# A decoder layer on eight cores: another order of its weight loads, convolution taps on one engine, and two small transfers issued at another place

## Chip, cores and metric

One Trainium2 chip, all eight NeuronCores, one launch. Every core computes 64 of the 512 tokens, with no exchange between cores. The metric is the time on the device of the slowest core, in microseconds (us).

## What is computed

The reference, cut to what matters (x is 512 tokens of 2048 channels, float32):

```
proj = x @ w_in                          # q, k (1024 columns each), v (1024), glu (2048)
attn = differential causal attention, 8 heads, relative bias
h    = a * sigmoid(gate)                 # glu columns, 1024 channels
h    = causal depthwise convolution of h, 31 taps, + conv_b
conv = silu(LayerNorm over channels of h)
x    = LayerNorm(alpha * x + concat(attn, conv) @ w_out)
q    = x @ wq; two top-16 searches over 128 keys per head, top 16 of their sums, 8 heads
y    = sum over 128 experts per token of g * gelu(x . u_table[e]) * v_table[e]
x    = LayerNorm(alpha * x + y)
```

## The kernel before

**Units and loads.** Weights come in loads of 1 MB (512 rows by 512 columns), and each load is two units of 256 rows. The string LOADS (line 71) is the order in which SP issues them and TensorE uses them: G is a GLU block (four blocks of eight units), K the keys (sixteen units), Q the queries of the core's own tokens, O the convolution's half of w_out, X the product of attention maps and x ("P x X"), V the values, A the attention's half of w_out, W the query weights of the retrieval. "K 6" is unit 6 of K. Each load goes to one of 16 rooms in SBUF; SP waits (lines 414 to 428) until TensorE has used the load that was in the room before. Up to load 35, a load takes the room of the load six places ahead of it.

**Exact products.** G, K and X units are "wide": ScalarE (ACT) copies the unit in a rounded format (hi, line 578, six high-half rooms of one unit each), VectorE (DVE) forms the rest (raw_low, line 1136), and TensorE makes three products of high and low halves. A K unit is 24 matmuls (lines 837 to 847, 849 to 860), a G unit 6 (lines 862 to 873). Q, O, A and W units are used as they are (own_unit, line 875). The tokens of x come transposed in five parts, each as a tail of 96 tokens (all that G and Q need) and a rest of 416 (K needs both); PARTS and PART_AT (lines 112, 113) and window_parts (line 159) say ahead of which unit a part is loaded and split in halves.

**Order of work.** Every engine has its own list, written out by hand: it goes through the units in the order of LOADS, and `then(kind, n, task)` puts a task behind unit n of a kind on that engine. The engines run their lists strictly in order and wait on semaphores. ACT's tasks stand in lines 759 to 809, TensorE's in lines 1035 to 1071, DVE's in lines 1429 to 1482. What matters around the change:

- GLU: ACT keeps a finished block (keep_glu, line 595), TensorE transposes it (line 951), ACT makes the sigmoid (line 601), DVE multiplies (glu_value, line 1179), and then the 31 taps of four channel tiles run: on DVE three tiles per instruction (conv_taps, line 1193, 128x192 elements), on GpSimd (POOL) the fourth (last_channels, line 494).
- The convolution's LayerNorm goes DVE, TensorE (conv_sums, line 968), ACT (conv_mean, conv_squares, conv_deviation, conv_swish, lines 616 to 632). conv_swish writes mixT, and TensorE's O units wait for it (line 933).
- Attention: keep_queries, turn_queries, query_blocks make the query blocks; per head there follow logits (line 974), softmax_start (line 1254), exps (line 648, which also issues the bias rows of the head two further on), map_weights, turn_maps (line 982), keep_map, map_low. POOL adds the mask to the bias rows (mask_bias, line 468). keep_keys (line 590) copies keys out of PSUM.
- Retrieval: POOL gathers the rows of u_table and v_table with 128 indirect DMAs of 1 MB each (line 521), DVE makes the dot products (line 1410), TensorE the weighted sums (line 1105).
- Two small transfers: x_own, the core's own rows (load_residual, line 684, issued by ACT behind V 0 into x1), and gb_second, gamma and beta of the last LayerNorm (line 448, issued by SP behind the last unit into gb2). x1, x1T and gb2 lie in the high-half rooms (lines 269 to 272).

## Time and profile before

| | us |
|---|---|
| median of 3 runs | 743.35 (741.94 to 743.48) |
| the profiled execution, time | 743.36 |
| its span (core 0, the slowest) | 741.6 |
| spans of the eight cores | 732.6 to 741.6 |
| TensorE, VectorE, ScalarE, GpSimd busy | 542.6, 372.9, 142.7, 205.1 |
| moved by DMA | 225.44 MB |

Times in rows are us from the start of the core's span, durations us unless marked ns. PE is TensorE's matmuls, SP the engine that issues the loads. "[3.9 <-X]" in a row is idle time of the engine just before it and what ended it. PEclk is the clock that TensorE was granted, as a share of full speed. A matmul row's duration is modelled; how long a run of matmuls takes is read from the chain, where they lie end to end.

### The profile page before, as it was taken

What the parts mean: (1) busy time and instruction counts of PE and PEld (TensorE: products, weight loads), DVE (VectorE), ACT (ScalarE), POOL (GpSimd) and SP (SyncE); (2) the same over time, 40 slices, a digit from 0 to 9 for tenths busy, and PEclk for the clock granted to TensorE, in tenths of its full rate; (3) what the DMA queues carried; (4) which work ended last, traced back from release to release, by engine and by line L of the source; (5) the groups of instructions that cost most, each with busy time, mean ns of one, the idle gap of its engine ahead of it and who ended that gap; (6) DMA issues with size and microseconds to landing.
All of it is one profiled execution on the core that took longest, in us unless ns stands there. A gap on an engine that the chain in (4) does not pass through costs nothing.

```text
span 741.6 us, 6068 instructions; the slowest of 8 cores (732.6 to 741.6 us)
## 1 busy us (share of the span) xinstructions
PE 542.6 (73%) x2174; PEld 269.9 (36%) x2174; DVE 372.9 (50%) x672; ACT 142.7 (19%) x252; POOL 205.1 (28%) x276
## 2 busy tenths in 40 slices
PE   7999979899799999985876545554555555455554
PEld 6677646578268863532221111111111111111112
DVE  3668883997440002454375753844444444444443
ACT  4566343422542111120101010100000000000001
POOL 1001960483000000126225253343333333323301
PEclk9999989999899988886675585557655575666577
DMA  8999897469697399999999999999999999999993
GB/s 246 328 330 309 265 342 239 118 213 287 230 315 271 129 283 342 341 346 340 323 344 342 342 341 325 343 340 341 345 330 333 344 342 333 336 336 343 342 329 131
DMA packets 33518, 225.44 MB, mean 304 GB/s; under 512 B 3912, under 2 KB 4936, under 8 KB 7120
## 3 DMA queue, kind: packets, MB, share of 16 engines
q0 software_dynamic: 18432, 134.23, 53.1%
q1 hardware_dynamic: 12912, 85.20, 34.7%
q10 hardware_dynamic: 2144, 5.62, 3.5%
q8 instruction: 17, 0.28, 0.1%
q14 instruction: 13, 0.11, 0.1%
HBM read 224.49 MB, written 0.54 MB: 303 GB/s over the span
## 4 chain that ended last, share of the span: by engine, by line
DMA 48%; PE 36%; DVE 6%; issue 6%; ACT 2%; POOL 1%; POOLq 0%; DVEq 0%; ACTq 0%
DMA raw<-peer_u,idx 40%; PE psum L881 7%; PE psum L845 7%; PE psum L907 6%; PE psum L858 5%; DMA raw<-weights 4%; DMA raw<-peer_v,idx 3%; PE psum L871 3%; PE psum L1003 2%; PE psum L925 2%; POOL raw L521 1%; DVE junk L1410 1%; PE psum L980 1%; PE psum L990 1%; DVE raw_low L1136 1%
## 5 line engine op out<-in xcount | busy, mean ns | idle before, releaser
L1105 PE MATMUL psum<-raw,spread 128*64 128x512 f32 x512 | 206.1, 952 | 158.3 <-DMA raw<-peer_v,idx 134.8
L1410 DVE SCALAR_TENSOR_TENSOR junk<-raw,x 128x2048 f32<-128x2048 f32 x64 | 146.7, 2292 | 177.5 <-DMA raw<-peer_u,idx 177.5
L1105 PEld LDWEIGHTS psum<-raw,spread 128*64 128x64 f32 x512 | 50.2, 193 | 313.4 <-DVE spread L1419 177.8
L521 POOL DMA_INDIRECT raw<-peer_u,idx x64 | 61.3, 957 | 252.1 <-DVE junk L1410 221.4
L1136 DVE TENSOR_TENSOR raw_low<-raw,hi 128x1024 fp32r<-128x1024 f32 x56 | 69.7, 1283 | 45.1 <-ACT hi L578 45.0
L822 ACT ACTIVATE gelu<-dots 128x1 f32<-128x1 f32 x64 | 12.6, 202 | 345.7 <-DVE junk L1410 345.7
L521 POOL DMA_INDIRECT raw<-peer_v,idx x64 | 70.5, 1101 | 19.5 <-issue 19.2
L578 ACT ACTIVATE hi<-raw 128x1024 fp32r<-128x1024 f32 x56 | 56.8, 1055 | 45.3 <-DMA raw<-weights 36.6
L845 PE MATMUL psum<-actT,hi 128*128 128x512 f32 x128 | 43.3, 421 | 8.7 <-DVE raw_low L1136 5.1
L858 PE MATMUL psum<-actT,hi 128*128 128x512 f32 x128 | 41.9, 409 | 0.3 <-DVE raw_low L1136 0.3
L871 PE MATMUL psum<-hi,actT 128*94 128x512 f32 x128 | 40.0, 393 | 1.0 <-DVE raw_low L1136 1.0
L881 PE MATMUL psum<-raw,mixT 128*64 128x512 f32 x128 | 35.4, 707 | 5.5 <-ACT mixT L631 4.8
L508 POOL TENSOR_TENSOR conv_pr<-conv_in,pars 128x64 f32<-128x64 f32 x62 | 29.8, 480 | 30.5 <-DVE conv_in L1188 30.5
L881 PE MATMUL psum<-raw,x1T 128*64 128x512 f32 x128 | 36.6, 731 | 0.0
L472 POOL TENSOR_TENSOR bias_t<-bias_t,pars 128x512 f32<-128x512 f32 x8 | 12.7, 1593 | 84.6 <-DMA bias_t<-bias_rows 84.6
L479 POOL TENSOR_TENSOR x<-x,gb 64x512 f32<-64x512 f32 x1 | 1.6, 1576 | 110.9 <-ACT x L709 110.9
L845 PEld LDWEIGHTS psum<-actT,hi 128*128 128x128 f32 x128 | 25.7, 205 | 15.7 <-DVE raw_low L1136 6.5
L1419 DVE TENSOR_SCALAR spread<-pair_sum,gelu,gate 128x64 f32<-128x64 f32 x64 | 20.4, 328 | 16.5 <-ACT gelu L822 16.5
L858 PEld LDWEIGHTS psum<-actT,hi 128*128 128x128 f32 x128 | 23.8, 188 | 9.0 <-issue 3.2
L845 PE MATMUL psum<-actT,raw_low 128*128 128x512 f32 x64 | 26.6, 416 | 0.0
L510 POOL TENSOR_TENSOR conv_y<-conv_pr,conv_y 128x64 f32<-128x64 f32 x60 | 25.2, 420 | 4.7
L1216 DVE TENSOR_TENSOR conv_y<-conv_pr,conv_y 128x192 f32<-128x192 f32 x60 | 25.7, 429 | 0.0
(180 smaller groups left out, 604.0 us busy)
## 6 DMA issues: line engine op xcount, KB each, us to landing
raw<-weights SPq DMA_DIRECT2D x71, 1024.0 KB, 14.4
raw<-x_loads SPq DMA_DIRECT2D x4, 1024.0 KB, 11.0
x_rest<-x_restT SPq DMA_DIRECT2D x3, 832.0 KB, 16.9
bias_t<-bias_rows ACTq DMA_DIRECT2D x16, 128.0 KB, 7.0
raw<-weights SPq DMA_DIRECT2D x2, 512.0 KB, 8.8
gb<-gb_first ACTq DMA_DIRECT2D x1, 1024.0 KB, 19.3
keysT<-keys_t ACTq DMA_DIRECT2D x1, 1024.0 KB, 10.8
raw<-peer_u,idx POOLq DMA_INDIRECT x64, 22.2
```

What stands on the lines that cost most here:

```text
L508: taps(nc.gpsimd.tensor_tensor(product, conv_in[:, ct, tap:tap + OWN], of_channel(tap), ALU.mult))
L521: nc.gpsimd.indirect_dma_start(row_buffer(slots[s]), None, table[0], bass.IndirectOffsetOnAxis(idx[:, j:j + 1], 0)).then_inc(arrived[s], 16)
L578: nc.scalar.activation(hi[:, n % HI_SLOTS, :, :], unit_raw(u), ACT.Copy).then_inc(unit_hi, 1)
L845: last = nc.tensor.matmul(psum[:, K_BANKS[c], :], w[wi][:, kk, c * P:(c + 1) * P], actT[:, kt, ai, :], start=(kt == 0 and n == 0), stop=(k ...
L858: last = nc.tensor.matmul(psum[:, K_BANKS[2 * pair + c], :], w[wi][:, kk, c * P:(c + 1) * P], actT[:, kt, ai, :], start=(kt == 0 and n == ...
L871: last = nc.tensor.matmul(psum[0:CONV_T, GLU_BANKS[b], :], actT[:, kt, ai, T - CONV_T:T], w[wi][:, kk, :], start=(kt == 0 and n == 0), sto ...
L881: last = nc.tensor.matmul(psum[kk * OWN:(kk + 1) * OWN, bank, :], lhs(kt0 + kk), w[:, kk, :], start=first, stop=end)
L907: last = nc.tensor.matmul(psum[:, bank, :], wide[wi], (pT_hi, pT_lo)[ai][:, kk, :], start=(kk == 0 and m == 0), stop=(kk == LK - 1 and m = ...
L1105: last = nc.tensor.matmul(psum[h * OWN:(h + 1) * OWN, ACC[b], :], spread[:, j % SPREADS, :], row_buffer(v_slots[j % len(v_slots)])[:, (2 * ...
L1136: nc.vector.tensor_tensor(unit_low(u), unit_raw(u), hi[:, wide_before(u) % HI_SLOTS, :, :].bitcast(F32), ALU.subtract).then_inc(unit_lo, 1)
L1216: conv(nc.vector.tensor_tensor(conv_y[:, half, :], products(tap), conv_y[:, half, :] if tap else of_channel(TAPS), ALU.add))
L1410: nc.vector.scalar_tensor_tensor(junk[:, j % 2, :], row_buffer(u_slots[s]), 1.0, x1[:, :], ALU.mult, ALU.mult, accum_out=dots[:, j:j + 1]) ...
```

## The change

LOADS has two GLU blocks (eight loads) in front, then the first K load; of the rest, GLU stands nearer to the front and K later. Tails of x are loaded with G units alone and rests with K units alone. POOL has no taps any more; DVE's tap instructions take four tiles (128x256). The task lists are set anew. x1 and gb2 lie in high-half rooms 2, 3 and 4, 5; x_own is issued by ACT once X 3 is used, gb_second by ACT once X 5 is used. The diff, cut to its core:

```diff
-CONV_DVE = 3
-LOADS = ("KGGGGG" * 2 + "KGG" + "GQ" * 4 + "K" + "QQKQQKKK" + "O" * 5 + "XOXXX"
+LOADS = ("G" * 8 + "KGGG" + "KGGQQG" + "KGGQQ" + "K" + "KQQKQQKK" + "O" * 5 + "XOXXX"
-PART_AT = {("K", 0): 0, ("K", 1): 1, ("G", 2): 2, ("G", 4): 3, ("G", 6): 4, ("K", 2): 2, ("K", 4): 3, ("K", 6): 4}
+PART_AT = {(kind, n): i for kind in "GK" for i, n in enumerate((0, 1, 2, 4, 6))}
-    if i is not None and (kind == "G" or n < 2):
+    if i is not None and kind == "G":
         tail(i)
-    x1, e_ = place("x1", [P, D], F32, HI)[0::2]
-    x1T, e_ = place("x1T", [P, KT, OWN], F32, e_)[0::2]
-    gb2, e_ = place("gb2", [P, 2, HALF], F32, e_)[0::2]
+    x1T = place("x1T", [P, KT, OWN], F32, HI)[0]
+    x1 = place("x1", [P, D], F32, HI + 2 * UK * CB * 4)[0]
+    gb2, e_ = place("gb2", [P, 2, HALF], F32, HI + 4 * UK * CB * 4)[0::2]
                 load_window(2 * l)
+                load_window(2 * l + 1)
                 load(l)
-            sp.wait_ge(unit_used, UNITS)
-            sp.dma_start(gb2[:, :, :], gb_second).then_inc(gb2_in, 16)
...
-            mask_bias(0)
-            mask_bias(1)
-            last_channels(0, 0, TAPS)
-            for n, h in enumerate(range(2, 5)):
-                last_channels(1, 6 * n, 6 * n + 6)
-                mask_bias(h)
-            last_channels(1, 18, TAPS)
-            for h in range(5, HEADS):
+            for h in range(HEADS):
                 mask_bias(h)
...
             def load_residual():
-                act.wait_ge(unit_used, at("V", 0))
+                act.wait_ge(unit_used, at("X", 3) + 1)
+            def load_last_norm():
+                act.wait_ge(unit_used, at("X", 5) + 1)
+                act.dma_start(gb2[:, :, :], gb_second).then_inc(gb2_in, 16)
...
ACT
+            then("G", 12, keep_glu, 0, 0)
+            then("G", 15, gate_sigmoid, 0)
+            then("G", 15, keep_glu, 0, 1)
+            then("G", 17, store_bias)
+            then("G", 17, lambda_exp)
+            then("G", 21, first_biases)
             then("G", 27, keep_glu, 1, 0)
-            then("K", 6, gate_sigmoid, 1)
+            then("G", 29, gate_sigmoid, 1)
-            then("K", 7, keep_keys, 7, range(0, 4))
+            then("K", 9, keep_keys, 7, range(0, 4))
             then("K", 13, exps, 0)
             then("K", 14, exps, 1)
...
+            then("K", 15, conv_mean)
+            then("K", 15, keep_map, 3)
             then("K", 15, exps, 4)
+            then("K", 15, conv_squares)
             then("K", 15, exps, 5)
             then("X", 1, conv_deviation)
             then("X", 1, conv_swish)
             then("X", 1, keep_keys, 15, range(6, 8))
+            then("X", 1, keep_map, 4)
+            then("X", 1, exps, 6)
             then("X", 1, keep_map, 5)
             then("X", 1, exps, 7)
...
                 then("X", 5 if n < 4 else 7, keep_px, n)
+                if n == 7:
+                    then("X", 7, load_residual)
+                if n == 11:
+                    then("X", 7, load_last_norm)
TensorE
-            then("K", 2, glu_transposes, 0, 0)
-            then("G", 19, glu_transposes, 0, 1)
-            then("G", 27, glu_transposes, 1, 0)
+            then("G", 11, glu_transposes, 0, 0)
+            then("K", 0, glu_transposes, 0, 1)
+            then("K", 4, glu_transposes, 1, 0)
             then("K", 6, glu_transposes, 1, 1)
-            then("K", 7, turn_queries, 0)
+            then("K", 6, turn_queries, 0)
...
+            then("K", 12, turn_queries, 1)
             then("K", 12, turn_maps, 2)
             then("K", 13, turn_maps, 3)
+            then("K", 13, logits, 4)
+            then("K", 13, conv_sums, 0)
+            then("K", 14, logits, 5)
+            then("K", 14, conv_sums, 1)
+            then("K", 15, turn_maps, 4)
             then("K", 15, logits, 6)
+            then("O", 1, turn_maps, 5)
             then("O", 2, logits, 7)
             then("O", 5, turn_maps, 6)
-            then("O", 7, turn_maps, 7)
+            then("O", 8, turn_maps, 7)
DVE
-                half = slice(4 * i, 4 * i + CONV_DVE)
+                half = slice(4 * i, 4 * i + 4)
...
+            then("K", 1, bias_by_distance)
+            then("K", 1, lambda_sums)
+            then("K", 1, glu_value, 0)
+            then("K", 1, conv_taps, 0, 0, 3)
+            then("G", 17, conv_taps, 0, 3, 6)
+            then("G", 19, map_signs)
+            then("G", 19, conv_taps, 0, 6, 9)
+            then("G", 21, conv_taps, 0, 9, 11)
+            then("K", 3, conv_taps, 0, 11, 15)
...
+            then("K", 7, glu_value, 1)
+            then("K", 7, conv_taps, 1, 0, 4)
             then("K", 9, query_blocks, 0)
+            then("K", 9, conv_taps, 1, 4, 10)
             then("K", 11, softmax_start, 0)
+            then("K", 11, conv_taps, 1, 10, 15)
             then("K", 11, map_weights, 0)
             then("K", 11, softmax_start, 1)
...
+            then("K", 15, conv_taps, 1, 24, 31)
+            then("K", 15, conv_sum)
+            then("K", 15, query_blocks, 1)
             then("K", 15, map_weights, 3)
             then("K", 15, map_low, 2)
+            then("K", 15, conv_centre)
             then("K", 15, softmax_start, 4)
+            then("K", 15, conv_square_sum)
             then("K", 15, map_low, 3)
             then("K", 15, softmax_start, 5)
+            then("K", 15, conv_scale)
+            then("K", 15, map_weights, 4)
```

## Rows read from the trace of the kernel before

**Rows 1.** Busy time by stretch: engines, granted clock, DMA share, GB/s.

```profile
core 0: us, PE busy (x) PEld busy (x) DVE busy (x) ACT busy (x) POOL busy (x), PEclk, DMA share, GB/s
235.00:255.00 20.00, 20.00 (x119) 16.65 (x120) 0.00 (x0) 4.18 (x7) 0.00 (x0) 1.00 0.25 96
255.00:335.00 80.00, 75.16 (x492) 38.76 (x486) 26.15 (x68) 12.65 (x26) 8.05 (x7) 0.83 1.00 326
500.00:600.00 100.00, 54.69 (x132) 12.98 (x128) 41.84 (x48) 3.25 (x16) 30.05 (x32) 0.64 0.99 338
```

**Rows 2.** Timeline of POOL: the third gather, core 0 and core 2.

```profile
327.49 0.94 POOL L521 DMA_INDIRECT raw<-peer_u,idx  x1 [4.50 <-DVE idx L1392]
...
318.01 0.94 POOL L521 DMA_INDIRECT raw<-peer_u,idx  x1 [4.51 <-DVE idx L1392]
```

**Rows 3.** The chain: V follows P x X, core 0 and core 2 (start, us).

```profile
252.90 3.20 PE psum L925 x55
...
251.98 4.08 PE psum L925 x71
```

**Rows 4.** Spans and mean granted clock of two cores.

```profile
core 0: 741.6 us, clock 0.777
...
core 2: 739.9 us, clock 0.782
```

**Rows 5.** TensorE's waits up to 253 us: us in total, times, longest.

```profile
PE psum L845 <- DVE raw_low L1136: 5.1, 2, 3.9
PE psum L881 <- ACT mixT L631: 4.8, 1, 4.8
...
PE psum L980 <- DVE qblk L1225: 2.0, 1, 2.0
```

**Rows 6.** The chain of work that ended last (start, us, what, matmuls).

```profile
52.52 13.60 PE psum L871 x60
...
106.08 8.47 PE psum L845 x24
...
114.88 5.52 PE psum L845 x24
...
126.09 0.27 DVE conv_y L1216
...
171.43 0.84 PE psum L990 x8
172.27 0.91 PE psum L980 x2
...
192.11 5.32 PE psum L881 x12
...
202.24 1.87 PE psum L881 x8
```

**Rows 7.** DMA issues: KB each, median us from issue to landing.

```profile
gb<-gb_second SPq DMA_DIRECT2D x1, 1024.0 KB, 11.9
...
x<-x_own ACTq DMA_DIRECT2D x1, 512.0 KB, 11.4
```

**Rows 8.** Timeline of ACT.

```profile
11.95 0.90 ACT L588 ACTIVATE actT<-x_rest 128x832 fp32r<-128x832 f32 x1 [0.88 <-DMA x_rest<-x_restT]
...
38.57 2.00 ACT L578 ACTIVATE hi<-raw 128x1024 fp32r<-128x1024 f32 x2 [1.43 <-DMA raw<-weights]
...
44.25 0.58 ACT L599 ACTIVATE glu_raw<-psum 94x512 f32<-94x512 f32 x1
...
138.38 0.72 ACT L650 ACTIVATE ex<-ex,neg_max 128x512 f32<-128x512 f32 x1 [4.78 <-DVE neg_max L1262]
```

**Rows 9.** Timeline of DVE.

```profile
37.67 1.88 DVE L1148 TENSOR_TENSOR actT<-x_rest,actT 128x1664 fp32r<-128x1664 f32 x1
...
39.66 2.36 DVE L1136 TENSOR_TENSOR raw_low<-raw,hi 128x1024 fp32r<-128x1024 f32 x2
...
73.22 0.97 DVE L1185 SCALAR_TENSOR_TENSOR conv_in<-psum,pars,glu_sg 128x94 f32<-128x94 f32 x4
74.23 0.28 DVE L1188 TENSOR_TENSOR conv_in<-conv_in,pars 128x120 f32<-128x120 f32 x1
```

More of the change, by code:

```diff
@@ L490, in last_columns @@
                 nc.gpsimd.tensor_tensor(y[:, cols], y[:, cols], gb2[:, 1, cols], ALU.add).then_inc(y_pool, 1)
-            taps = Steps(pool, pool_tap)
-            def last_channels(i, t0, t1):
-                ct = 4 * i + CONV_DVE
-                pool.wait_ge(conv_in_ok, i + 1)
-                if i and t0 == 0:
-                    pool.wait_ge(pool_conv, 1)
-                y_ct = conv_y[:, ct, :]
-                def of_channel(n):
-                    return chan[:, ct, n:n + 1].broadcast_to([P, OWN])
-                for tap in range(t0, t1):
-                    product = conv_pr[tap % 3][:, CONV_DVE, :]
-                    taps.wait(1)
-                    taps(nc.gpsimd.tensor_tensor(product, conv_in[:, ct, tap:tap + OWN], of_channel(tap), ALU.mult))
-                    taps.wait()
-                    add = nc.gpsimd.tensor_tensor(y_ct, product, y_ct if tap else of_channel(TAPS), ALU.add)
-                    if tap < TAPS - 1:
-                        taps(add)
-                    else:
-                        add.then_inc(pool_conv, 1)
             def gather(table, slots, arrived, j):
@@ L776, in _ @@
             then("K", 15, keep_map, 1)
+            then("K", 15, exps, 3)
+            then("K", 15, keep_queries, 1)
             then("K", 15, keep_keys, 11, range(4, 6))
-            then("K", 15, exps, 3)
             then("K", 15, keep_map, 2)
+            then("K", 15, conv_mean)
+            then("K", 15, keep_map, 3)
             then("K", 15, exps, 4)
-            then("K", 15, keep_map, 3)
+            then("K", 15, conv_squares)
             then("K", 15, exps, 5)
-            then("X", 1, keep_map, 4)
-            then("X", 1, conv_mean)
-            then("X", 1, conv_squares)
-            then("X", 1, keep_keys, 15, range(6, 8))
             then("X", 1, conv_deviation)
             then("X", 1, conv_swish)
+            then("X", 1, keep_keys, 15, range(6, 8))
+            then("X", 1, keep_map, 4)
+            then("X", 1, exps, 6)
             then("X", 1, keep_map, 5)
-            then("X", 1, exps, 6)
             then("X", 1, exps, 7)
@@ L1193, in conv_taps @@
             def conv_taps(i, t0, t1):
-                half = slice(4 * i, 4 * i + CONV_DVE)
+                half = slice(4 * i, 4 * i + 4)
                 dve.wait_ge(conv_in_ok, i + 1)
                 def of_channel(n):
-                    return chan[:, half, n:n + 1].broadcast_to([P, CONV_DVE, OWN])
+                    return chan[:, half, n:n + 1].broadcast_to([P, 4, OWN])
                 def products(tap):
-                    return conv_pr[tap % 3][:, 0:CONV_DVE, :]
+                    return conv_pr[tap % 3][:, :, :]
                 def multiply(tap):
@@ L1450, in _ @@
             then("K", 13, softmax_start, 2)
-            then("K", 13, conv_taps, 1, 14, 19)
+            then("K", 13, conv_taps, 1, 19, 24)
             then("K", 13, map_weights, 2)
```

51 lines of the change are left out of this document (9 added, 42 removed).

## Prediction

> **What bounds the kernel now.** I read the spans of the cores first, then the chain of waits around the end of P x X, the gathers on POOL, the busy shares by stretch, TensorE's waits and the two timelines. The reader is to see two stages with different limits. From about 255 us on the 16 DMA engines are busy at a share of 1.00 and 0.99 and move 326 to 338 GB/s, while from 235 to 255 us their share is 0.25: all rooms are full then and P x X frees them slowly [rows 1]. That the full queue sets the end, and not the chain of LayerNorm and routing that leads to the first gathers, is seen by comparing cores: core 2 issues its third gather 9.5 us ahead of core 0 (318.01 against 327.49), but finishes P x X only 0.9 us ahead (251.98 against 252.90) and ends 1.7 us ahead (739.9 against 741.6) [rows 2 to 4]. So the end is the end of P x X plus what the DMA queue still has to move. Up to P x X the limit is TensorE with what it waits for: 5.1 us in two waits for the low halves (one of 3.9 ahead of K unit 6), 2.0 for the query blocks, 4.8 for mixT ahead of O [rows 5]. After the first and the last of these it also runs slow: 24 matmuls took 8.47 us where 5.52 is usual, 12 of O took 5.32 where 8 take 1.87 [rows 6].
>
> The sum is made against the profiled execution: 743.36 us with a span of 741.6, equal to the median of the runs (743.35).
>
> **The two transfers.** x_own (512 KB) and gb_second (1024 KB) [rows 7] are issued today at V 0 and behind the last unit, both in the full stretch. The change issues them behind X 3 and X 5, in the stretch of share 0.25. 1.573 MB at 338 GB/s [rows 1] is **4.65 us** off the full queue. On ACT the two issues stand behind copies of pxT that already wait for the same units, so their waits add none, and ACT is busy 4.18 of 20 us there [rows 1]; the copies behind them cover an issue. On SP a wait and an issue go, and only the store is behind them. Bounds: 0 if that stretch were not full, 4.65 otherwise; I take all of it, as the share row is at 0.99 there.
>
> **GLU first: the front.** A G unit costs TensorE 1.36 us (60 matmuls in 13.60), so 2.72 a load, less than the 3.1 us that 1.049 MB take at 338 GB/s; a K load costs 11.0 [rows 1, 6]. Eight G loads in front thus make the start a matter of landings. K unit 2's load, the seventh, landed at 38.5 [rows 8] with tails of 768 KB, rest parts of 1664 and weights of 7168 (sizes from the shapes). In the new order K unit 0's load, the ninth, lands with 768, 832 and 9216, and the same parameters: 1216 KB more, 3.7 us, so 42.2. Load 7 is 1856 KB ahead of it and lands at 36.6; the high half takes 1.0 and the low half 1.18 [rows 8, 9], so G 14 starts at 38.8 and G 15 ends at 41.3 (1.18 + 1.36 later). ACT keeps GLU block 1 there and only then converts rest part 0 and K 0: 0.58 + 0.90 + 1.0 [rows 8], and the low half 1.2, so K 0 starts at **45.0**, after 3.7 us of idle. The low clock may follow: between 0 and 2.95 (8.47 less 5.52, after 3.9 idle); I take the middle, 1.5. K 0 ends at 52.0.
>
> **DVE in front of K 2.** The value step of GLU now waits behind K 1's low half for the transposes that TensorE does after K 0; six G units are queued behind it on DVE, and TensorE waits for them. From 52.0 DVE has: the value step 1.25, eleven taps (23 instructions), seven low halves 8.3, rest part 1.9 [rows 9]. A tap instruction of 192 elements starts every 0.27 us when POOL is quiet [rows 6]; at 256 the row bounds it by 0.27 and 0.36 (a third more); nearest is 0.33, as not all of it grows. 7.7 + 11.4 = 19.1 gives 71.1. TensorE alone would need 5.5 + 6 x 1.36 = 13.7, so it waits 5.4. From there TensorE sets the pace again: five K units 27.5, ten G units 13.6, eight own-row units at 0.935 (1.87 for two) 7.5, in all 48.6, so K 6 ends at 119.7; with about 1 us for the small transposes and signs, 120.7. Today it ends at 114.55 (106.08 + 8.47), its waits of 3.9 and the slow clock included. **+6.2 us.** Bounds: -1 (no DVE wait, no slow clock) to +10 (slow in the G run too).
>
> **From K 6 to O.** Work is the same. The 2.0 for the query blocks goes: keep_keys moves from K 7 to K 9 on ACT, so K 8 and K 9 are converted while TensorE is at K 7, and the query blocks behind them on DVE are done before K 8 ends. The sums of the convolution stand one K unit earlier on TensorE (behind K 13 and K 14), so the 4.8 for mixT would turn into a lead of 0.7; but on ACT the deviation now stands behind head 5's exponential (0.72) and the two high halves of X 0 (2.0) [rows 8]. I keep 2.0 of wait, between 0 and 4.8. **-4.8 us** (2.0 + 2.8). No taps on POOL leaves DVE with 62 instructions of 0.33 for 62 of 0.27 alone in that half, 4 us more, on an engine that waits there for the softmax; priced at nothing, and 4 us if that cover is gone.
>
> **O.** The 2.5 us of low clock (5.32 less 12 x 1.87 / 8) go with the long wait, but head 5's map is now turned here (0.84) [rows 6], and heads 6 and 7 come later against the O loads: between -2.5 and +2.5, I take 0.
>
> Sum: +6.2 - 4.8 + 0 - 4.65 = -3.25, so **740.1 us**.
>
> **The rivals.**
> A, my forecast: 736.5 to 744.5.
> B, more gain: the DVE wait of 5.4 is covered and mixT's 2.0 goes: 740.1 - 7.4 = 732.7, or 735 with a part of it. For it: the wait is the difference of two long sums, 19.1 and 13.7, from rows of other stretches. Against it: the order of DVE as written.
> C, slower: the first exponential comes too late. exps(0) stands on ACT behind the high half of K 13, whose room is that of load 24: two query units today, K 8 and K 9 in the new order. Today it runs 23.8 us after K 6's end (138.38 - 114.55) [rows 6, 8]; then the room would come free some 18.4 us after (three K units and two logits at 0.91), and with 3.1 us of loading at the least and 2 of conversion it runs at 23.5, or at 27 if landing takes as long again. DVE stands idle ahead of head 0's weights from about 19 on, with the remaining taps queued behind it, and TensorE's turn of head 0 stands behind K 10, which ends at 28.4 (four K units, four own-row units, two logits). If the exponential is later than that, all waits reach TensorE; with the 8 us of idle passed on, 748.1. Against it: 27 is just below.
> D, slower: the clock falls in the GLU runs, where TensorE has short idles all the time. In the gathers it is busy 54.69 of 100 us and is granted 0.64; at 2.72 busy in 3.1 it may keep 1.00 [rows 1]. At 0.64 eight loads would take 4.25 each, 9.2 more: 749.3. The Trainium skill, TensorE: Matmul & The Clock Gate, section "A second HAM failure mode: psum-queue depth-cycling", has a kernel where short idles between groups of matmuls made the clock swing; by it this rival holds, by the share of 2.72 in 3.1 it does not, and no stretch of this trace has that share with idles so regular.
> E, the transfers are hidden anyway: then -4.65 goes and 744.8 is left. Against it are the two cores above.
>
> **How the numbers follow.** Chances: A 0.45, B 0.18, C 0.15, D 0.12, E 0.10. Below 741.9 is faster by over 0.2% and above 744.8 slower, about what a measurement can tell from no change. A gives 0.25 faster, 0.17 same, 0.03 slower; B all faster; C 0.03 same and 0.12 slower; D all slower; E 0.05 and 0.05: 0.43, 0.25, 0.32. The range leaves out the far half of B and of D and a little of each: 735 to 748.5; for A alone 736.5 to 744.5.
>
> **What would show it.** Right: K 0's first matmul near 45 after a wait of 3 to 4 us; waits for low halves of 4 to 6 us in all between 53 and 72; K 6 ending near 121; O starting 70 to 75 us after that; both transfers landing before 255; end less end of P x X smaller by 4 to 5 us than the 488.7 of today (741.6 - 252.9). Wrong: K 2 started by 66; a granted clock below 1 before 40 us; a first exponential over 28 us after K 6; or the end not following P x X.

## The result, and the profile after

The changed kernel takes 748.32 us (median), the kernel before 743.29: a ratio of 1.0067 with a 95% interval of 1.0047 to 1.0087, so it is slower by 5.0 us where 740.1 was forecast. Measured a second time, unchanged, it was at 1.0090 (1.0070 to 1.0111). The profiled execution took 747.32 us with a span of 745.5 on core 5, the slowest; before, core 5 had 740.8, and the slowest, core 0, 741.6 [rows 4]. Core 5 is used on both sides below.

| core 5, us | before | after | difference | forecast |
|---|---|---|---|---|
| end of K 6 | 114.9 | 126.0 | +11.1 | +6.2 |
| from there to the first O unit | 77.5 | 77.4 | -0.1 | -4.8 |
| from there to the end of P x X | 60.6 | 60.8 | +0.2 | 0 |
| from there to the end | 487.8 | 481.3 | -6.5 | -4.65 |
| end | 740.8 | 745.5 | +4.7 | -3.25 |

The chain of waits up to V on core 5 of the changed kernel (start, us, what), which answers to [rows 3, 6]:

```profile
26.09 11.21 PE psum L844 x36
...
46.85 8.30 PE psum L818 x24
55.52 1.00 DVE conv_in L1158 x4
...
75.22 12.81 PE psum L818 x48
...
120.31 5.67 PE psum L818 x24
...
198.07 2.76 ACT mixT L596 x8
...
264.18 5.83 PE psum L898 x104
```

36 matmuls of G take 11.21 us where 13.60 x 36 / 60 = 8.16 was the price; K 0 (the first row of L818) takes 8.30 where 5.52 was; the value step of GLU starts at 55.52 and K 2 only at 75.22, with VectorE in between. K 6 is the unit that ends at 126.0. P x X ends at 264.18, before at 252.90 [rows 3].

TensorE's waits up to 265 us on the same core, to be laid beside [rows 5] (us in total, times, longest):

```profile
PE psum L844 <- DVE raw_low L1109: 7.8, 4, 3.4
PE psum L818 <- DVE raw_low L1109: 6.1, 2, 3.7
PE psum L963 <- DVE jmat L1243: 3.8, 2, 3.4
PE psum L844 <- issue: 3.3, 1, 3.3
...
PE psum L953 <- ACT kT L558: 0.4, 1, 0.4
```

On core 5 before, the waits for low halves were these:

```profile
PE psum L845 <- DVE raw_low L1136: 5.9, 2, 4.2
PE psum L871 <- DVE raw_low L1136: 1.0, 2, 0.9
```

So the low halves now cost 13.9 us of wait against 6.9 (L844 and L871 are G units, L818 and L845 K units); the waits for query blocks and for mixT are gone from the list. In place of the latter stands jmat, head 4's map weights, 3.4 us at once.

Busy time by stretch on core 5, for [rows 1]:

```profile
core 5: us, PE busy (x) PEld busy (x) DVE busy (x) ACT busy (x) POOL busy (x), PEclk, DMA share, GB/s
20.00:30.00 10.00, 6.57 (x21) 4.17 (x20) 5.91 (x6) 4.01 (x4) 0.00 (x0) 0.75 0.99 339
...
44.00:54.00 10.00, 7.15 (x20) 5.69 (x21) 6.30 (x25) 8.48 (x10) 0.00 (x0) 0.66 1.00 346
...
246.20:266.20 20.00, 20.00 (x118) 16.64 (x118) 0.00 (x0) 4.19 (x7) 0.00 (x0) 1.00 0.53 175
```

P x X ends 11.2 us later than on core 5 before (253.0), so the stretch of 235 to 255 us before is 246.2 to 266.2 here. The two transfers lie ahead of its end (DMA share 0.53 where 0.25 stood; 175 GB/s for 96). But the clock falls in the two stretches ahead of 54 us, each time behind a wait for a low half (3.43 us ahead of the matmul at 26.09, 3.67 ahead of K 0). The issues, for [rows 7], with us to landing: x_own starts at 242.5, gb_second at 253.3, both land before P x X ends, and both are quicker than in the full queue.

```profile
gb<-gb_second ACTq DMA_DIRECT2D x1, 1024.0 KB, 8.6
...
x<-x_own ACTq DMA_DIRECT2D x1, 512.0 KB, 10.1
```

Where TensorE waits 3.4 us behind K 15 (core 5, timelines of ACT, DVE and TensorE):

```profile
192.71 2.01 ACT L543 ACTIVATE hi<-raw 128x1024 fp32r<-128x1024 f32 x2 [0.38 <-issue]
194.73 1.28 ACT L591 ACT_TABLE_LOAD   x1
196.03 0.22 ACT L591 ACTIVATE conv_std<-psum 128x64 f32<-128x64 f32 x1
```
```profile
196.28 0.55 DVE L1222 RECIPROCAL conv_std<-conv_std 128x64 f32<-128x64 f32 x1 [4.80 <-ACT conv_std L591]
...
198.14 0.89 DVE L1243 TENSOR_SCALAR jmat<-pair_sum,rsum,sign 128x64 f32<-128x64 f32 x1
```
```profile
199.09 1.96 PE L963 MATMUL psum<-jmat,ex 128*128 128x64 f32 x8 [3.37 <-DVE jmat L1243]
201.45 2.05 PE L953 MATMUL psum<-kT,qblk 128*128 128x512 f32 x2 [0.40 <-ACT kT L558]
```

ACT converts X 0 and X 1 (2.01 us) and loads a table ahead of the deviation; VectorE waits 4.80 for that with head 4's weights queued behind conv_scale; TensorE's turn of head 4 waits for the weights, and the O units stand behind it. Turn and logits then run at half speed (1.96 and 2.05 where [rows 6] have 0.84 and 0.91; the granted clock from 199.0 to 203.4 us is 0.51).

### The profile page after: what moved, and what is told of

Its sections match the earlier page's. It is cut to its first block, busy times and chain, and to the rows that moved or that the text cites. A ratio compares the mean times of both kernels' runs of the same rounds, so it can differ in the third digit from the quotient of the medians.

```text
span 745.5 us, 5947 instructions; the slowest of 8 cores (736.7 to 745.5 us)
## 1 busy us (share of the span) xinstructions
PE 530.0 (71%) x2174; PEld 266.3 (36%) x2174; DVE 372.6 (50%) x672; ACT 144.5 (19%) x254; POOL 166.4 (22%) x152
## 4 chain that ended last, share of the span: by engine, by line
DMA 46%; PE 32%; DVE 10%; issue 6%; ACT 2%; POOL 2%; SPq 1%; ACTq 0%; POOLq 0%; DVEq 0%
DMA raw<-peer_u,idx 40%; PE psum L854 6%; PE psum L880 6%; PE psum L818 6%; PE psum L844 4%; PE psum L831 4%; DMA raw<-peer_v,idx 3%; DMA raw<-weights 3%; PE psum L898 2%; DVE raw_low L1109 2%; POOL raw L493 2%; PE psum L1078 1%; DVE junk L1382 1%; PE psum L953 1%; PE psum L963 1%
## 5 line engine op out<-in xcount | busy, mean ns | idle before, releaser
L1078 PE MATMUL psum<-raw,spread 128*64 128x512 f32 x512 | 203.3, 939 | 159.9 <-DMA raw<-peer_v,idx 140.4
L1109 DVE TENSOR_TENSOR raw_low<-raw,hi 128x1024 fp32r<-128x1024 f32 x56 | 66.5, 1225 | 28.0 <-ACT hi L543 27.8
L493 POOL DMA_INDIRECT raw<-peer_v,idx x64 | 68.4, 1069 | 17.3 <-issue 17.3
L468 POOL TENSOR_TENSOR bias_t<-bias_t,pars 128x512 f32<-128x512 f32 x8 | 30.3, 3802 | 165.6 <-DMA bias_t<-bias_rows 165.6
L844 PE MATMUL psum<-hi,actT 128*94 128x512 f32 x128 | 43.6, 424 | 11.1 <-DVE raw_low L1109 7.8
L818 PE MATMUL psum<-actT,hi 128*128 128x512 f32 x128 | 43.2, 420 | 6.1 <-DVE raw_low L1109 6.1
L854 PE MATMUL psum<-raw,mixT 128*64 128x512 f32 x128 | 30.5, 619 | 0.7 <-ACT mixT L646 0.7
L854 PE MATMUL psum<-raw,x1T 128*64 128x512 f32 x128 | 30.8, 632 | 0.0
L818 PEld LDWEIGHTS psum<-actT,hi 128*128 128x128 f32 x128 | 25.6, 204 | 13.3 <-DVE raw_low L1109 7.0
L844 PEld LDWEIGHTS psum<-hi,actT 128*94 128x94 f32 x128 | 21.5, 173 | 23.2 <-DVE raw_low L1109 10.1
L1179 DVE TENSOR_TENSOR conv_pr<-conv_in,pars 128x256 f32<-128x256 f32 x62 | 27.6, 447 | 0.1
L844 PE MATMUL psum<-raw_low,actT 128*94 128x512 f32 x64 | 26.7, 417 | 0.0
L818 PE MATMUL psum<-actT,raw_low 128*128 128x512 f32 x64 | 26.6, 416 | 0.0
## 6 DMA issues: line engine op xcount, KB each, us to landing
raw<-x_loads SPq DMA_DIRECT2D x4, 1024.0 KB, 11.2
```

Source lines behind the costliest of these rows:

```text
L468: nc.gpsimd.tensor_tensor(b, b, pad_s, ALU.add).then_inc(bias_ok, 1)
L493: nc.gpsimd.indirect_dma_start(row_buffer(slots[s]), None, table[0], bass.IndirectOffsetOnAxis(idx[:, j:j + 1], 0)).then_inc(arrived[s], 16)
L818: last = nc.tensor.matmul(psum[:, K_BANKS[c], :], w[wi][:, kk, c * P:(c + 1) * P], actT[:, kt, ai, :], start=(kt == 0 and n == 0), stop=(k ...
L844: last = nc.tensor.matmul(psum[0:CONV_T, GLU_BANKS[b], :], actT[:, kt, ai, T - CONV_T:T], w[wi][:, kk, :], start=(kt == 0 and n == 0), sto ...
L854: last = nc.tensor.matmul(psum[kk * OWN:(kk + 1) * OWN, bank, :], lhs(kt0 + kk), w[:, kk, :], start=first, stop=end)
L1078: last = nc.tensor.matmul(psum[h * OWN:(h + 1) * OWN, ACC[b], :], spread[:, j % SPREADS, :], row_buffer(v_slots[j % len(v_slots)])[:, (2 * ...
```

## The experiments

Each kernel was timed against the kernel before on the same chip. Unit times are means over the eight cores of one profiled execution: end of K 2, of K 6, first O unit, end of P x X, and from there to the end. The kernel before was profiled once, in the first measurement (the first two rows). There and on chip 14 no core was granted a clock of 0.81 ahead of the end of P x X; in every other profile of the table most or all cores were, in stretches. So unit times of different chips can differ by up to 5 us without an edit, and where that matters kernels of one chip are compared.

| kernel | chip | ratio (95%) | K 2 | K 6 | O | P x X | to end |
|---|---|---|---|---|---|---|---|
| before | – | 1 | 46.4 | 113.2 | 190.9 | 251.4 | 486.5 |
| changed | – | 1.0067 (1.0047-1.0087) | 80.7 | 124.1 | 200.8 | 261.7 | 479.7 |
| changed, again | 13 | 1.0090 (1.0070-1.0111) | 80.6 | 126.8 | 204.4 | 265.3 | 480.4 |
| transfers only | 11 | 0.9924 (0.9897-0.9950) | 47.3 | 114.6 | 194.1 | 254.4 | 481.3 |
| transfers only, again | 6 | 0.9916 (0.9891-0.9941) | 47.0 | 113.8 | 192.4 | 252.6 | 480.2 |
| transfers, taps on VectorE | 2 | 0.9939 (0.9922-0.9957) | 47.1 | 113.9 | 194.1 | 254.3 | 481.5 |
| exponentials earlier | 11 | 1.0077 (1.0048-1.0107) | 80.7 | 126.6 | 203.3 | 264.1 | 480.2 |
| taps later | 11 | 0.9989 (0.9968-1.0009) | 74.1 | 120.5 | 197.8 | 258.6 | 481.0 |
| warm ahead of K 0 | 11 | 1.0040 (1.0017-1.0062) | 78.1 | 123.7 | 200.7 | 261.2 | 480.8 |
| ACT's tail order | 13 | 1.0064 (1.0048-1.0081) | 80.7 | 126.8 | 201.9 | 263.8 | 480.2 |
| GpSimd taps put back | 13 | 1.0158 (1.0139-1.0178) | 78.1 | 124.1 | 209.7 | 270.2 | 480.2 |
| taps later + tail order | 13 | 0.9972 (0.9953-0.9991) | 73.4 | 119.2 | 194.4 | 256.4 | 480.2 |
| same + K in second place | 2 | 0.9958 (0.9941-0.9974) | 72.4 | 117.9 | 193.3 | 255.3 | 480.7 |
| same + GLU tasks later | 6 | 0.9994 (0.9980-1.0009) | 73.0 | 120.1 | 195.0 | 256.5 | 481.2 |
| same + bias rows later | 14 | 0.9875 (0.9857-0.9892) | 65.6 | 111.7 | 186.7 | 248.7 | 482.9 |
| taps later + tail order, warm | 14 | 0.9892 (0.9875-0.9910) | 70.4 | 113.8 | 188.2 | 250.3 | 482.4 |
| on one chip: transfers only | 1 | 0.9923 (0.9895-0.9951) | 46.9 | 113.9 | 192.4 | 252.6 | 480.9 |
| taps later + tail order | 1 | 0.9976 (0.9957-0.9996) | 73.5 | 119.6 | 193.9 | 255.6 | 480.7 |
| the same, warm | 1 | 0.9946 (0.9921-0.9972) | 71.2 | 117.2 | 191.7 | 253.2 | 480.5 |
| taps later + tail order, K second, GLU tasks and bias rows later | 1 | 0.9918 (0.9890-0.9946) | 67.6 | 115.3 | 190.6 | 253.3 | 481.2 |

**The two transfers alone**, in the kernel before:

```diff
-                act.wait_ge(unit_used, at("V", 0))
+                act.wait_ge(unit_used, at("X", 3) + 1)
-            sp.wait_ge(unit_used, UNITS)
-            sp.dma_start(gb2[:, :, :], gb_second).then_inc(gb2_in, 16)
+                act.wait_ge(unit_used, at("X", 5) + 1)
+                act.dma_start(gb2[:, :, :], gb_second).then_inc(gb2_in, 16)
-            then("V", 0, load_residual)
+                if n == 7: then("X", 7, load_residual)
+                if n == 11: then("X", 7, load_last_norm)
```

> The kernel before with the two transfers alone: x_own behind X 3, gb_second behind X 5, x1 and gb2 in high-half rooms as in the changed kernel; order, taps and tasks of before. Theory (the transfers are worth what they take of the full queue, and a little more because the queue is fuller right after P x X): P x X ends where it does before, between 248 and 253 us by core; end less end of P x X falls from a mean of 486.5 to between 479.5 and 482; the time is 4.7 to 6.9 us below the kernel before, about 737. Rival (hidden anyway; the smaller tail of the changed kernel comes from its later P x X): within 1 us of the kernel before, tail still 485 to 487.

Measured 0.9924: 5.7 us faster. On core 6, its slowest, P x X ends at 254.85, 2.0 us later than on core 0 before, so the stretch is taken 2 us later, with the columns of [rows 1]:

```profile
237.00:257.00 20.00, 20.00 (x119) 16.67 (x119) 0.00 (x0) 4.18 (x7) 0.00 (x0) 1.00 0.55 162
```

The share of 0.25 became 0.55, and the mean from the end of P x X to the end fell from 486.5 to 481.3. That part of the theory holds, and so does the time; the rival falls. One expectation was missed: P x X ended 3.0 us later than in the profile of the kernel before (1.2 in the two repeats). The limited clock of these chips fits that, but the kernel before was not profiled on them. The repeat gave the same time:

> The kernel before with the two transfers alone, once more, on the chip of the other run of this call, to be compared with it: 0.991 to 0.994 of the kernel before, as the first time.

Every kernel with the transfers moved has 479.7 to 482.9 in the last column, the longest where P x X ends first. So this part is a gain of 5 to 6 us in the order of before, and the short last column shows it in every other order too.

**The exponentials earlier**, in the changed kernel:

```diff
-            then("K", 13, exps, 0)
-            then("K", 14, exps, 1)
+            then("K", 11, exps, 0)
+            then("K", 13, exps, 1)
```

> The changed kernel with two tasks of ACT moved: the exponential of head 0 behind K 11 instead of K 13, that of head 1 behind K 13 instead of K 14. Theory (the first exponential is late because it stands behind the high half of K 13, whose load waits for the room of K 8 and K 9): it runs at about 144 to 145 us instead of 154.2, VectorE's idle of 9.5 us ahead of head 0's weights goes to under 1, TensorE's wait of 3.4 us ahead of the first map turn goes, and the time is 3 to 4 us below the changed kernel's 748.3, so 744.5 to 745.5; more than 4 if mixT is ready earlier too. Rival (the loads of K 12 and K 13, which land at 151 and 155, hold TensorE in any case; the idle only moves): the exponential is early, but K 15 ends within 1 us of 195.7 and the time stays at 747.5 to 749.

In the changed kernel the first exponential ran at 154.24 on core 5, 28.2 us after K 6, and VectorE waited 9.5 us for it:

```profile
155.09 0.16 DVE L1239 RECIPROCAL rsum<-esum 128x1 f32<-128x1 f32 x1 [9.51 <-ACT ex L615]
```

With the edit it runs at 144.81 on core 6, and VectorE's idle there is gone:

```profile
144.81 0.72 ACT L615 ACTIVATE ex<-ex,neg_max 128x512 f32<-128x512 f32 x1 [4.42 <-DVE neg_max L1234]
```

But TensorE's waits from 130 to 215 us are as before the edit (3.8, 0.4 and 0.8 on core 5 of the changed kernel), and so is the time (1.0077 between 1.0067 and 1.0090):

```profile
PE psum L963 <- DVE jmat L1243: 3.2, 1, 3.2
PE psum L953 <- ACT kT L558: 1.3, 1, 1.3
PE psum L831 <- ACT kT L558: 0.8, 1, 0.8
```

My theory fell, and the reading under it: the 3.4 us of jmat, which I had put at head 0's turn, belong to head 4's, behind K 15.

**VectorE's taps later**, in the changed kernel (the taps that follow are moved on in the same way, up to G 31):

```diff
-            then("K", 1, conv_taps, 0, 0, 3)
-            then("G", 17, conv_taps, 0, 3, 6)
-            then("G", 19, conv_taps, 0, 6, 9)
-            then("G", 21, conv_taps, 0, 9, 11)
-            then("K", 3, conv_taps, 0, 11, 15)
+            then("K", 3, conv_taps, 0, 0, 4)
...
-            then("G", 29, conv_taps, 0, 26, 28)
+            then("G", 29, conv_taps, 0, 15, 24)
+            then("G", 31, conv_taps, 0, 24, 28)
```

> The changed kernel with VectorE's first eleven taps of block 0 taken from between the low halves ahead of K 2 and put, with the others moved on behind them, behind K 3 to G 31. Theory (VectorE's work ahead of K 2 is what TensorE waits for): K 2's first matmul at 69 to 70 us instead of 75.2, K 6 ends at 120 to 121 instead of 126.0, and the time is 5 to 6 us below the changed kernel's 748.3, so 742.5 to 743.5. Rival 1 (the loads behind set the pace once TensorE is ahead; K 4's load landed at 93.7 with its room free at 88): K 2 starts at 69 to 70, but K 6 ends at 124 or later and under 2 us are left. Rival 2 (the taps moved are late for the block 1 value step): the wait comes back ahead of K 8.

Measured 0.9989, 5.8 us below the changed kernel by the ratios, and 6.6 us below the kernel with the exponentials earlier, which is as slow as the changed one and ran on the same chip. TensorE's waits for low halves up to 90 us were 7.8 and 6.1; on core 4 of this run:

```profile
PE psum L844 <- DVE raw_low L1109: 5.5, 3, 2.2
PE psum L818 <- DVE raw_low L1109: 4.0, 2, 3.7
```

All but 0.3 of these lie ahead of 53 us: the first loads and K 0's 3.7. K 2 ends 6.6 us earlier on the mean, K 6 3.6 to 6.3, and the taps fit later. The theory holds, both rivals fall.

**Idle matmuls in the wait ahead of K 0**, in the changed kernel:

```diff
+            then("G", 15, keep_clock, 14, K_BANKS[0])
             then("K", 0, glu_transposes, 0, 1)
```

> The changed kernel with 14 idle matmuls of 128x128 on TensorE between G 15 and K 0, into the bank that K 0 then starts anew: nothing that the output depends on. They fill the wait of 3.7 us ahead of K 0. Theory (K 0 is slow because of that wait: 24 matmuls took 8.3 us with half of them at the lower clock): K 0 takes 5.5 to 6, the value step of GLU on VectorE starts 2.5 to 2.9 us earlier, and as VectorE sets the pace up to K 2 all of it reaches the end: 745.4 to 746. Rival (the clock is low there whatever TensorE does, or the landings behind set the pace): K 0 still over 7.5 us, or no change at the end.

K 0's 24 matmuls, from the chain of core 0:

```profile
44.75 5.78 PE psum L818 x24
```

So the wait made K 0 slow. K 0 takes 6.2 us on the mean instead of 7.9 and ends 1.8 us earlier. 1.0040 against 1.0067 is 2.0 us, a little under the 2.3 expected; against the kernel with the exponentials earlier, on the same chip, it is 2.8. The intervals overlap in both cases, so the time alone does not prove it; the pair on chip 1 below does.

**ACT's order at the end of K**, in the changed kernel:

```diff
-            then("X", 1, conv_deviation)
-            then("X", 1, conv_swish)
-            then("X", 1, keep_keys, 15, range(6, 8))
+            then("K", 15, conv_deviation)
+            then("K", 15, keep_keys, 15, range(6, 8))
+            then("K", 15, conv_swish)
```

> The changed kernel with three tasks of ACT moved: the deviation of the convolution's LayerNorm ahead of the high halves of X 0 and X 1, and the last keys ahead of conv_swish. Theory (the wait between K 15 and O is ACT's order: exponential of head 5, two high halves for X, table load, deviation, table load, mixT, keys; TensorE's turn of head 4 waits behind conv_scale on VectorE): TensorE's wait of 3.4 us ahead of that turn goes to under 1, the first O unit starts 3 to 4.5 us earlier behind K 15 (7.7 us to 3.5 to 4.5), and the time is 3 to 4.5 us below the changed kernel's. Rival (X 0's high halves, now later, delay P x X; or the O loads aren't there): the first O unit is earlier, P x X ends within 1.5 us of the changed kernel's.

> The changed kernel unchanged, on the chip of the other runs of this call, so that they have it beside them: 0.5 to 0.9% above the kernel before.

Beside the changed kernel on the same chip (1.0090) it has 1.0064: 1.9 us, less than expected, and the intervals overlap; what the edit does is read from the trace. TensorE's waits from 130 to 215 us, core 3:

```profile
PE psum L854 <- ACT mixT L596: 3.0, 1, 3.0
PE psum L963 <- DVE jmat L1243: 1.0, 2, 0.7
PE psum L831 <- ACT kT L558: 0.8, 1, 0.8
```

O starts 2.5 us earlier, and a wait of 3.0 for mixT is next in line. From O to P x X 0.9 us is given back. The rival put that to X 0's high halves or to the O loads, but TensorE has no wait from there to X 0; it is slow behind the 3.0. The same six microseconds on core 3, with this order and in the changed kernel beside it:

```profile
206.00:212.00 6.00, 5.98 (x20) 2.37 (x18) 3.98 (x5) 3.20 (x4) 0.00 (x0) 0.57 0.67 235
```
```profile
206.00:212.00 6.00, 6.00 (x21) 2.24 (x22) 2.99 (x5) 1.20 (x3) 0.00 (x0) 0.69 0.17 37
```

Head 5's turn takes 1.94 us here and 1.11 there, head 7's logits 1.73 and 1.06. P x X ends 1.5 us earlier: the rival's number, not its reason.

**GpSimd's taps put back** in the changed kernel (CONV_DVE = 3 and last_channels as in the kernel before):

> The changed kernel with the taps as before: three channel tiles per instruction on VectorE (128x192), the fourth on GpSimd; all else as changed. Theory (a tap instruction of three tiles beside GpSimd's taps takes VectorE as long as one of four tiles alone, so GpSimd was no help): tap instructions at 0.38 to 0.41 us from one to the next where GpSimd works, low halves 0.05 to 0.1 us longer, K 2 0.5 to 2 us later, and the time is 0 to 3 us above the changed kernel's. Rival (the loss of GpSimd's help is what made the changed kernel slower): 3 us or more below the changed kernel's.

1.0158, 5.1 us slower than the changed kernel beside it, more than the theory allowed and opposite to its rival. K 6 comes 2.7 us earlier (I put that to the narrower instructions, 0.27 us apart while GpSimd still waits for the bias rows or masks them), but K 15 5.7 later: VectorE, core 2, waits for GpSimd's sums with the map weights queued behind:

```profile
184.82 1.04 DVE L1239 TENSOR_REDUCE conv_s<-conv_y 128x64 f32<-128x512 f32 x1 [5.49 <-POOL conv_y L484]
```

In this order GpSimd's taps would be late. Taking them off it costs 2.7 us up to K 6 and gives 8.4 from there to K 15, so on balance it is no part of the loss.

**The same part alone**, on the kernel before with the transfers:

> The kernel before with the two transfers, and now also without taps on GpSimd: four channel tiles per instruction on VectorE; LOADS and all tasks as before. It shows the third part of the change alone, beside the run with the two transfers alone (0.9924 of the kernel before). Theory (in the order of before VectorE's taps lie beside TensorE's work, and an instruction of four tiles alone, 0.335 us, is shorter than one of three beside GpSimd, 0.38 to 0.41): taps at 0.335, no new wait of TensorE, the time within 2 us of the run with the transfers alone, ratio 0.990 to 0.995. Rival (GpSimd's share was needed: in the second half VectorE has 62 longer instructions where GpSimd was quiet part of the time): mixT later, a longer wait ahead of O, 3 us or more above it.

0.9939 beside 0.9924 and 0.9916: within 2 us, the theory holds. Tap instructions on core 6 start 0.335 us apart (each is busy for 0.42, and they overlap):

```profile
87.46 0.42 DVE L1182 TENSOR_TENSOR conv_pr<-conv_in,pars 128x256 f32<-128x256 f32 x1
87.79 0.42 DVE L1192 TENSOR_TENSOR conv_y<-conv_pr,conv_y 128x256 f32<-128x256 f32 x1
88.13 0.42 DVE L1182 TENSOR_TENSOR conv_pr<-conv_in,pars 128x256 f32<-128x256 f32 x1
```

TensorE's waits for the query blocks and for mixT are 3.1 and 5.3 us there, against 2.0 and 4.8 without this part (second run of the transfers only, core 7); that is what is left of the rival.

**Taps later and tail order together:**

> The changed kernel with both orders mended: VectorE's taps behind K 3 as in the run of that alone, and ACT's tail order as in the run of that alone. If the two losses lie one behind the other on TensorE's path (theory), the gains add: 8.5 to 10 us below the changed kernel's, 0.4 to 0.7% below the kernel before. If the loads set the pace once TensorE is early (rival): no more than 7 us below the changed kernel's.

0.9972 against 1.0090 on the same chip: 8.8 us, beside 5.8 (6.6 within its chip) and 1.9 alone. The two losses add.

**K's load in second place.** What stayed open was whether eight GLU loads in front are slow by themselves. LOADS begins `"GK" + "G" * 10` instead of `"G" * 8 + "KGGG"`; tasks behind K 0 and K 1 move to G 15 to G 19; taps and tail as in the kernel just above.

> The kernel with both orders mended (taps behind K 3, ACT's tail order) and K's first load as the second load instead of the ninth; the tasks of VectorE and TensorE that stood behind K 0 and K 1 go behind G 15 to G 19. Theory (eight GLU loads in front leave TensorE without work, since one of them gives it 2.7 us and takes 3.1 us to come, and K units, 11 us a load, would fill these gaps): K 0 runs by 26 us, no wait of 3.7 us, K 2 ends 4 to 7 us earlier than 73.4, K 6 at 113 to 116 instead of 119.2, and the time is 3 to 6 us below the kernel with both mended (0.9972 of the kernel before): ratio 0.989 to 0.993. Rival (the loads behind are late by as much, since the rest parts of x for K 0 and K 1 now come in front of the GLU loads): K 2 or K 6 within 1.5 us of the mended kernel, ratio 0.995 to 0.998.

Only 0.9958. The rival's number, but not its reason: on ACT (core 2) the copy of the second GLU block held the high halves of G 16 and later back.

```profile
53.51 0.59 ACT L564 ACTIVATE glu_raw<-psum 94x512 f32<-94x512 f32 x1 [5.07 <-PE psum L844]
```

So that copy and the tasks that hang on it went further back (keep_glu, store_bias and lambda_exp behind G 21, the transposes behind K 2, signs and value step behind K 3):

> The kernel with K's load in second place once more, with what held it in that run taken out of ACT's way: there ACT waited 5.1 us for G 15 (the second GLU block's copy) with the high halves of G 16 and later behind it. Now that copy, the bias rows and the exponential of lambda stand behind G 21's high half, the second transposes behind K 2, the signs and the value step behind K 3, the taps behind G 23. Theory (with eight GLU loads in front it is the lack of work and then ACT's and VectorE's GLU chain that make TensorE wait, not the landings): TensorE's waits between 50 and 70 us go from 5.3 to under 2, K 2 ends at 67 to 70 instead of 72.4, and the ratio to the kernel before is 0.988 to 0.993. Rival (the landings of the loads set K 2's start): K 2 ends at 71 or later, ratio 0.994 to 0.998.

0.9994, no gain: now the first bias rows stood ahead of K 2's rest part on ACT (core 2), where ACT waits for their store (the row shows an idle ACT without a releaser; that it is the store is my reading of the list, and the next run bears it out).

```profile
61.91 1.59 ACT L553 ACTIVATE actT<-x_rest 128x1664 fp32r<-128x1664 f32 x1 [5.62 <-issue]
```

The next run moves one task (`then("G", 21, first_biases)` to G 25):

> The run before with one task more out of ACT's way: the first bias rows, for whose store ACT waited 5.6 us with K 2's rest part and high half behind it, go from G 21 to G 25. Theory (tasks of GLU and of the biases in ACT's and VectorE's order, not the landings, hold TensorE ahead of K 2): K 2 starts at 60 to 63 us instead of 68, TensorE waits under 2 us between 55 and 70, and the ratio to the kernel before falls to 0.988 to 0.994. Rival (the landings, or VectorE's taps that now all stand behind K 3, set K 6): K 2 is early, but K 6 ends at 117 us or later and the ratio stays at 0.995 to 1.000.

0.9875 (736.42 us against 745.73). K 2 ends at 65.6 and K 6 at 111.7: what held K 2 in this order was the place of tasks on ACT, and not the landings. The one task is worth 5 to 7 us at the end of K 2 (73.0, then 65.6, and 67.6 when repeated below); how much of the ratio is the order's and how much the chip's stood open.

**Both orders mended, and K 0 warm:**

> The kernel with both orders mended (ratio 0.9972) with the 14 idle matmuls ahead of K 0. Theory (the cold half of K 0 is a loss of its own, 1.5 to 3 us): K 0 ends 1.5 to 2 us earlier, at 51 to 52 instead of 53.1 on the mean of the cores, and the ratio is 0.993 to 0.996. Rival (with the taps out of the way another wait ahead of K 2 takes it back): ratio 0.9965 to 0.999.

0.9892, more than either side expected. Between this run and the mended kernel without it (another chip), K 0 ends 2.4 us earlier (50.7 against 53.1), and another 2.4 lie between the ends of K 2 and K 6 (43.4 against 45.8), where nothing was changed; this chip granted the full clock there (last section). Ahead of K 2 the chain of core 2 runs over ACT's issues of the bias rows (start, us, what):

```profile
58.36 1.40 ACTq L601
...
60.64 1.61 ACT actT L553
```

So the task that held K 2 in the order with K's load in second place stands in its way with eight GLU loads in front as well. It was not moved there.

**Four kernels on one chip**, to tell the order's share from the chip's:

> The kernel before with the two transfers alone, as the measure for the other three on this chip: 0.991 to 0.994.

> The best kernel so far (0.9875: K in second place, GLU tasks and bias rows later), once more beside the three others of this call on one chip. Theory (its gain is that of the order, not of a chip that grants more clock): 0.985 to 0.990, and 0.3 to 0.6% below the kernel with the transfers alone. Rival (the chip): within 0.2% of the kernel with the transfers alone.

> The kernel with taps later, tail order and the idle matmuls (0.9892), once more. If the warm K 0 is worth what it showed alone, it lies 0.2 to 0.4% below the mended kernel without it on this chip; if the 0.8% between the two runs was its own, 0.6% or more.

> The changed kernel with taps later and tail order (0.9972), once more. If the chip's clock is what moved it, it lies at 0.990 to 0.994 where TensorE is granted 1.00 in its busy stretches, and at 0.996 to 0.999 where it is granted less.

They came to 0.9923, 0.9918, 0.9946 and 0.9976. On this chip the rival holds: the kernel with K's load in second place and all tasks mended is 6 us faster than the kernel before, but so is the old order with the two transfers alone, and between these two nothing can be told. K 6 now ends at 115.3 where 111.7 was measured before, at a granted clock of 0.81 and 0.83 in two stretches that TensorE filled (core 7; on core 6 it was 1.00 from 50 to 120 us there). The idle matmuls are worth 0.3%, 2.2 us by the ratios, and each of the five runs with them was faster than each of the ten without.

With the order of the change itself, eight GLU loads in front, the mended kernel is 4 us behind transfers alone (1.7 with the idle matmuls) by the ratios. K's load in second place, with the GLU tasks and the bias rows later, takes these 4 us back. Which of its three edits does it is not separated: the first alone brought nothing clear of the chip's noise, and the bias rows were never moved with eight GLU loads in front. So on this chip what remains of the change, when its own waits are gone, is the gain of the transfers; the new order of the loads shows none. On chip 14 the two mended kernels had 0.9875 and 0.9892, but the transfers alone were not run there, so for a chip that grants the full clock it stays open.

## Why the prediction was wrong

**Which kind of wrong.** The forecast was 3.25 us faster; 4.7 slower came out on core 5. The steps missed by +4.9 (the front), +4.7 (from K 6 to O), +0.2 (O to P x X) and -1.9 (the transfers).

**From K 6 to O: the step that failed.** I credited 2.8 us for mixT because the convolution's sums stand one K unit earlier on TensorE, and 2.0 for the query blocks. The latter did go (0.8 for keys is left): K 6 to K 15 took 69.7 us, before 70.7. The former did not: I had named that the deviation stands behind an exponential and X 0's high halves, and still kept only 2.0 of wait, without following the list to the end. On VectorE head 4's weights are queued behind conv_scale, on TensorE head 4's turn and head 6's logits ahead of O. From K 15 to O it takes 7.7 us, before 6.8, where I had forecast 2.8 less: a wait of 3.4 for head 4's weights, 0.4 for keys, and the turn and logits behind it at half speed, 4.0 us for both. That low clock I had left out of this step; I let it go with the long wait. The tail-order run showed the place: 2.5 us of O came from three lines of ACT.

**The front: right mechanism, mis-sized.** It missed by 4.9 us and ended outside my bounds (-1 to +10). K 0 started at 46.85 (45.0 forecast) after a wait of 3.67 (3.7); low halves cost 5.5 us between 53 and 76 (5.4); VectorE's 19.7 us from K 0's transposes to K 2 stood at 19.1, and its tap instructions came every 0.335 us (0.33). What was too small: G 15 ended 1.9 us late (below, under rival D); K 0 took 8.3 and not 7.0; VectorE's part 0.6 more; and K 2 to K 6 took 50.8 and not 49.6, K 2 itself 7.4 where 5.5 was priced, behind its wait of 2.4. The taps-later run confirms the DVE term (5.8 to 6.6), the warm run that of K 0 (2.0 to 2.8). What I did not see is that the taps fit behind K 3.

**The transfers:** right, and larger than 4.65 (5.2 to 6.3 on the means of the cores, 5.7 to 6.3 by the ratios of three runs). Why it is more than the 4.65 at 338 GB/s no run shows. Rival E falls.

**Rival C** (late exponential, 748.1) has the time nearly right for the wrong reason: its condition came true (28.2 us), and the idle was 9.5, but TensorE met none of it; the edit that removed it changed nothing. **Rival D**: the clock did fall in the GLU run on core 5, to 0.75 between 20 and 30 us, where TensorE was busy 6.57 of 10, but G 15 ended only 1.9 us late there, not 9.2. Most of the 1.9 isn't the clock's: core 0 of the same execution was granted 1.00 all through the run and still ended its last four G units at 42.64, 1.3 us late (first its busy time by stretch, then the chain).

```profile
12.00:44.00 32.00, 23.75 (x98) 14.26 (x96) 18.52 (x18) 19.32 (x26) 0.00 (x0) 1.00 0.99 335
```
```profile
36.78 5.86 PE psum L844 x24
```

By the Trainium skill, TensorE: Matmul & The Clock Gate, section "A second HAM failure mode: psum-queue depth-cycling", short idles between groups make the clock swing; the trace bears that out only in part: on core 5 the clock fell behind one wait of 3.43 us, while core 0, with waits of up to 2.64 in the run, stayed at 1.00. **Rival B** needed K 2 early; the change did not have it, and with the taps behind K 3 it came (K 2 starts 6.2 us earlier on the mean, 5.4 were priced).

**"Wrong" signs** that I had written: a clock below 1 before 40 us came, and a first exponential past 28. The first was worth at most 1.9 us up to G 15, the second nothing.

## What to carry to other kernels

Follow a moved task on each engine to the thing it blocks last: a strictly ordered list makes a 2 us conversion in the wrong place a 3 us wait two engines further on, and here such places cost more than the change gave. An idle of 9.5 us on an engine proves nothing until the bound engine waits for it; the cheap test is to remove the idle. Time a bundle's parts alone: the two transfers were worth 0.8% by themselves, and the bundle hid it.

## What the runs showed of the hardware

**GpSimd starves beside VectorE's taps.** The mask of the bias rows on GpSimd, core 5 of the changed kernel (two instructions, the shortest, median and longest of them in ns, then a later one alone):

```profile
69.67 22.01 POOL L468 TENSOR_TENSOR bias_t<-bias_t,pars 128x512 f32<-128x512 f32 x2 [66.61 <-DMA bias_t<-bias_rows]
L468 POOL TENSOR_TENSOR bias_t<-bias_t,pars x2: 2079/11026/19973, 69.7 to 89.6; 128x512 f32<-128x512 f32 x2
...
179.72 1.09 POOL L468 TENSOR_TENSOR bias_t<-bias_t,pars 128x512 f32<-128x512 f32 x1 [6.56 <-DMA bias_t<-bias_rows]
```

The first took 20.0 us, the second 2.1. During the first VectorE went from one tap to the next in 0.335 us and from there to low halves and a rest part without a pause, up to a wait of 0.54 at 88.7; the mask ended at 89.6. The Trainium skill, SBUF — State Buffer, section "SBUF: two separate sides", has a shared port that one of the two engines holds for a whole instruction while the other waits; the trace agrees that GpSimd waits, and shows that it can wait through 24 taps and seven low halves in a row.

**A fully busy TensorE isn't always at full clock.** Core 3 of the changed kernel, 100 to 110 us, in the second measurement of it and in the first:

```profile
100.00:110.00 10.00, 10.00 (x42) 8.30 (x41) 2.54 (x3) 4.48 (x7) 0.00 (x0) 0.81 0.96 318
```
```profile
100.00:110.00 10.00, 10.00 (x48) 8.27 (x47) 5.49 (x8) 4.14 (x7) 0.00 (x0) 1.00 0.99 319
```

Busy throughout in both, granted 0.81 in the one and 1.00 in the other; K 2 to K 6 took 46.2 and 43.4 us on the means. The kernel with taps later, tail order and idle matmuls shows the same on core 2 of chip 14 and of chip 1:

```profile
75.00:120.00 45.00, 45.00 (x205) 31.22 (x204) 38.68 (x77) 19.00 (x22) 6.01 (x2) 1.00 0.93 302
```
```profile
75.00:120.00 45.00, 45.00 (x194) 30.25 (x193) 34.71 (x68) 19.00 (x22) 23.57 (x1) 0.93 0.91 299
```

All eight cores have 1.00 in this stretch on chip 14, and 0.89 to 0.95 on chip 1. This fits the step from 1.0067 to 1.0090, and it is why small differences between runs on different chips are not read as causes here. The kernel before gains nothing from it (745.73 us on chip 14, 745.65 on chip 1, with a mean granted clock of 0.788 and 0.776 over whole runs); the two mended kernels are 3.3 and 3.5 us faster on chip 14 than on chip 1. If the transfers alone gained there what they gained on chips 11, 6 and 1 (0.9916 to 0.9924), the best mended kernel at 0.9875 would be 3 to 4 us ahead of them; that is an estimate from these ratios, and no run shows it. The Trainium skill, TensorE: Matmul & The Clock Gate, section "Seeing it yourself", tells of a limiter that takes a die under load to 13/16 of full speed; the 0.81 agrees with that, and the Trainium skill doesn't say there that a chip can be without it under the same load, as the 1.00 shows.
